# Interleaving the first two weight products behind a norm, k tile by k tile, in a four-layer transformer kernel

### Which function is being tuned?

```python
hl = modulate(rms_norm(x_lat, norm1_g[l]), sh1, sc1)
pa, q, k, v, pc = project(hl, P, rope)          # h @ w_in; pc is split into conv's a and g
a, g = jnp.split(pc, 2, axis=-1)
y = dwconv(a * jax.nn.sigmoid(g), P["conv_w"], P["conv_b"])
...
h2 = modulate(rms_norm(x_lat, norm2_g[l]), sh2, sc2)
gt = dwconv(h2 @ P["w_gate"], P["ffn_conv_w"], P["ffn_conv_b"])
x_lat = x_lat + g2 * ((jax.nn.silu(gt) * (h2 @ P["w_val"])) @ P["w_down"])
```

### What was edited?

Behind six norms (the mixer norm of layers 0 and 1, the feed-forward norm of all four layers) the first two products are taken together: for each k tile, three matmuls of the first product into one bank and three of the second into another. Both products then end together. The splits that belonged to the second product's place stand at the pair's second half. The stages that consume the feed-forward's second product are put two beats later.

```diff
+    def pair(self, first, second, then, also):
+        assert GI[second] == GI[first] + 1
+        for part in range(2):
+            self.order.append(("pair", GI[first], part))
+            self.beat()
+        self.after += [iter(then), iter(also)]
...
-    for i in range(2):
-        w.product(("conv_g", layer, i), [[("conv_gate", layer, i)]])
-        w.product(("conv_a", layer, i), [[("conv_in", layer, i)]])
+    w.pair(("conv_g", layer, 0), ("conv_a", layer, 0), [[("conv_gate", layer, 0)]], [[("conv_in", layer, 0)]])
+    w.product(("conv_g", layer, 1), [[("conv_gate", layer, 1)]])
+    w.product(("conv_a", layer, 1), [[("conv_in", layer, 1)]])
...
-            w.product(("gate", layer, j), apart(("act", layer, j), ("act_taps", layer, j), idle=gap - 1))
-            w.product(("value", layer, j), apart(("hid", layer, j), ("hid_split", layer, j), idle=gap - 1))
+            gate = apart(("act", layer, j), ("act_taps", layer, j), idle=gap - 1)
+            value = apart(("hid", layer, j), ("hid_split", layer, j), idle=gap - 1)
+            if j == 0:
+                w.pair(("gate", layer, j), ("value", layer, j), gate, [[], []] + value)
+                continue
+            w.product(("gate", layer, j), gate)
+            w.product(("value", layer, j), value)
...
+    def pair(gi, part):                      # TensorE
+        grps = GROUPS[gi:gi + 2]
+        if part == 0:
+            m.pair_banks = [bank_for(*grp.key, small=0) for grp in grps]
+        ks = parts_of(grps[0], part)
+        for k in ks:
+            for grp, bank in zip(grps, m.pair_banks):
+                q.wait_ge(*at("lo", grp.split))
+                _, lo = m.weights(grp)
+                hi, n = m.high(grp), width_of(grp)
+                z_hi, z_lo = activations(grp, grp.k0 + k)
+                mm(bank[:, 0:n], hi[:, k, :], z_hi, start=part == 0 and k == ks[0], stop=False)
+                mm(bank[:, 0:n], hi[:, k, :], z_lo, start=False, stop=False)
+                i = mm(bank[:, 0:n], lo[:, k, :], z_hi, start=False, stop=part == 1 and k == ks[-1])
+                if part == 1 and k == ks[-1]:
+                    i.then_inc(*products.inc("group", GI[grp.key]))
...
+    def pair(gi, part):                      # ScalarE and VectorE
+        for t in SPLITS_AT[gi + part]:
+            split(t)
...
+    def pair(gi, part):                      # SyncE
+        product(gi + 1, part)
```

More of the change, by code:

```diff
@@ L1016, in head_values @@
         ins.then_inc(*sums.inc("head_values", layer, n))
-    stages = dict(start=start, product=product, norm=norm, final=final, qk_sum=qk_sum, qk_norm=qk_norm, qk_rot=qk_rot, conv_mean=conv_mean,
+    stages = dict(start=start, product=product, pair=pair, norm=norm, final=final, qk_sum=qk_sum, qk_norm=qk_norm, qk_rot=qk_rot, conv_mean=conv_mean,
                   conv_sums=conv_sums, conv_norm=conv_norm, gmlp=gmlp, att_scores=att_scores, att_turn=att_turn, att_values=att_values,
@@ L1344, in branch_out @@
         act(m.h_hi_r[:, j, 0:T], m.half[3 * (j % 2)], ACT.Copy).then_inc(*made.inc("y_high", layer, j))
-    stages = dict(start=start, product=product, norm=norm, final=final, lam=lam, row=row, conv_gate=conv_gate, qk_raw=qk_raw,
+    stages = dict(start=start, product=product, pair=pair, norm=norm, final=final, lam=lam, row=row, conv_gate=conv_gate, qk_raw=qk_raw,
                   qk_root=qk_root, v_out=v_out, u_out=u_out, vg_out=vg_out, vg_norm=vg_norm, gmlp=gmlp,
@@ L1378, in product @@
         for t in SPLITS_AT[gi] if part == 0 else ():
+            split(t)
+    def pair(gi, part):
+        for t in SPLITS_AT[gi + part]:
             split(t)
@@ L1822, in branch_out @@
             *made.inc("y_low", layer, j))
-    stages = dict(start=start, product=product, mod=mod, norm=norm, final=final, lam=lam, conv_in=conv_in, tap=tap,
+    stages = dict(start=start, product=product, pair=pair, mod=mod, norm=norm, final=final, lam=lam, conv_in=conv_in, tap=tap,
                   conv_centre=conv_centre, conv_root=conv_root, conv_norm=conv_norm, qk_root=qk_root, qk_norm=qk_norm,
@@ L1958, in final @@
         q.wait_ge(*at("stored"))
-    stages = dict(start=start, product=product, params=load_next_params, rel=load_rel, final=final)
+    stages = dict(start=start, product=product, pair=pair, params=load_next_params, rel=load_rel, final=final)
     walk(order, stages)
```

### What did one profiled run look like?

The page is one execution under the profiler, slowest core; times in us unless marked ns, Lnnn a source line. Parts: engine busy times, 40 slices in busy tenths (PEclk is TensorE's granted clock), DMA queues, the critical chain, the costliest instruction groups (busy, mean ns, idle before and its releaser), DMA issues.

```text
span 2302.7 us, 30748 instructions
## 1 busy us (share of the span) xinstructions
PE 2039.5 (89%) x12376; PEld 1764.0 (77%) x12376; DVE 1524.4 (66%) x2742; ACT 904.7 (39%) x1515; POOL 277.0 (12%) x343
## 2 busy tenths in 40 slices
PE   4996568799999879877999998899999998899998
PEld 4784446587788668567899886768999886768998
DVE  3699658976687688778866475546446476546445
ACT  2333332333133143444454444524444444524443
POOL 0020000122122102001220110000220110000220
PEclk9998768899999989878999998999999999999999
DMA  8233103346765744335755342134555342134543
GB/s 319 83 137 119 46 28 116 139 169 211 263 236 202 243 173 138 109 134 193 263 184 176 133 153 77 66 127 168 187 182 183 120 151 92 65 128 151 188 170 133
DMA packets 70206, 354.29 MB, mean 154 GB/s; under 512 B 7472, under 2 KB 11952, under 8 KB 47536
## 3 DMA queue, kind: packets, MB, share of 16 engines
q1 hardware_dynamic: 43424, 255.32, 31.5%
q0 software_dynamic: 26640, 97.01, 11.9%
HBM read 351.24 MB, written 1.05 MB: 153 GB/s over the span
## 4 chain that ended last, share of the span: by engine, by line
PE 57%; DVE 29%; ACT 6%; DMA 5%; issue 3%; SPq 1%; DVEq 0%; POOL 0%
PE psum L801 15%; PE psum L802 14%; PE psum L803 14%; DVE sb_mod_scratch L1396 6%; DVE r_ring L1372 5%; DMA sb_modring<-w_modT 4%; PE psum L844 3%; PE psum L828 3%; ACT sb_hi L1037 2%; DVE sb_tmp L1492 2%; PE psum L750 2%; DVE sb_tmp L1437 1%; ACT sb_tmp L1311 1%; PE psum L859 1%; DVE sb_cols L1591 1%
## 5 line engine op out<-in xcount | busy, mean ns | idle before, releaser
L801 PE MATMUL psum<-r_h_hi,sb_hi 128*128 128x256 f32 (+1 forms) x2608 | 834.0, 320 | 35.2 <-DVE r_h_lo L1429 20.7
L1372 DVE TENSOR_TENSOR r_ring<-sb_ring,sb_hi 128x1024 fp32r<-128x1024 f32 (+3 forms) x490 | 555.1, 1135 | 434.4 <-ACT sb_hi L1037 433.9
L803 PE MATMUL psum<-r_h_hi,r_ring 128*128 128x256 f32 (+1 forms) x2608 | 808.9, 310 | 0.0
L802 PE MATMUL psum<-r_h_lo,sb_hi 128*128 128x256 f32 (+1 forms) x2480 | 765.3, 309 | 0.0
L1037 ACT ACTIVATE sb_hi<-sb_ring 128x1024 fp32r<-128x1024 f32 (+3 forms) x490 | 477.8, 976 | 623.0 <-PE psum L803 554.9
L801 PEld LDWEIGHTS psum<-r_h_hi,sb_hi 128*128 128x128 f32 x2608 | 501.8, 192 | 109.8 <-issue 49.9
L803 PEld LDWEIGHTS psum<-r_h_hi,r_ring 128*128 128x128 f32 x2608 | 503.1, 193 | 26.4
L802 PEld LDWEIGHTS psum<-r_h_lo,sb_hi 128*128 128x128 f32 x2480 | 479.6, 193 | 21.9
L1396 DVE SCALAR_TENSOR_TENSOR sb_mod_scratch<-sb_modring,sb_crow 128x1024 f32<-128x1024 f32 x224 | 287.6, 1284 | 68.4 <-DMA sb_modring<-w_modT 53.9
L801 PE MATMUL psum<-r_arena,sb_hi 128*128 128x256 f32 (+1 forms) x704 | 220.3, 313 | 13.5 <-DVE r_ring L1372 13.4
L803 PE MATMUL psum<-r_arena,r_ring 128*128 128x256 f32 (+1 forms) x704 | 218.4, 310 | 0.0
(11 more groups left out here) (239 smaller groups left out, 2138.7 us busy)
## 6 DMA issues: line engine op xcount, KB each, us to landing
sb_ring<-w_stream SPq DMA_DIRECT2D x176, 1024.0 KB, 4.8
sb_modring<-w_modT POOLq DMA_DIRECT2D x176, 512.0 KB, 3.7
sb_ring<-w_stream SPq DMA_DIRECT2D x64, 704.0 KB, 3.9
sb_arena<-w_mod SPq DMA_DIRECT2D x8, 512.0 KB, 12.8
sb_ring<-w_stream SPq DMA_DIRECT2D x4, 912.0 KB, 4.4
sb_ring<-w_stream SPq DMA_DIRECT2D x4, 768.0 KB, 4.1
sb_ring<-w_stream SPq DMA_DIRECT2D x4, 640.0 KB, 3.9
sb_mix<-w_modT POOLq DMA_DIRECT2D x4, 512.0 KB, 11.3
```

Source lines behind the costliest of these rows:

```text
L801: mm(m.now[:, 0:n], hi[:, k, :], z_hi, start=begin, stop=False)
L802: mm(m.now[:, 0:n], hi[:, k, :], z_lo, start=False, stop=False)
L803: i = mm(m.now[:, 0:n], lo[:, k, :], z_hi, start=False, stop=end)
L1372: tt(rounded, plain, m.high(grp).bitcast(F32), ALU.subtract).then_inc(*lows.inc("lo", t))
```

### How fast was the old version?

| | |
|---|---|
| median of 3 runs | 2301.49 us (2297.06 to 2306.57) |
| the profiled execution's own time | 2303.96 us |
| its span in the profile | 2302.7 us |
| mean granted TensorE clock | 0.933 |
| TensorE busy | 2039.5 us (89%) |
| VectorE busy | 1524.4 us (66%) |
| ScalarE busy | 904.7 us (39%) |
| GpSimd busy | 277.0 us (12%) |
| chain that ended last | TensorE 57%, VectorE 29%, ScalarE 6%, DMA 5% |

### What was predicted before the run?

The prediction took VectorE's making of activations to pace TensorE behind each norm; gains of 5, 7 and about 2.5 us, summed as 15, less 5 given back left 10 us net: 2291 us, range 2283 to 2300.

### Faster or slower?

The kernel needs nearly the same time, 0.33% less.

| | before | after |
|---|---|---|
| median | 2301.71 us (17 runs) | 2294.25 us (2289.54 to 2302.82, 17 runs) |
| the profiled execution's own time | 2303.96 us | 2293.54 us |
| its span | 2302.7 us | 2292.2 us |
| mean granted clock | 0.933 | 0.932 |
| TensorE, VectorE, ScalarE busy | 2039.5, 1524.4, 904.7 us | 2032.7, 1525.4, 903.5 us |

The ratio after to before is 0.9967, with a 95% interval of 0.9957 to 0.9976: faster by 0.33%, about 7.5 us. The two profiled executions are 10.5 us apart in span, more than the medians are.

A forecast was written before the change was run, and what follows sets the result against it.

The forecast's parts named there:

- What bounds the place: Behind each norm, TensorE consumes activations as fast as VectorE makes them; the second product, moved into the norm, can be won.
- The three starts that it gave as successive k tiles: First layer's feed-forward: k tiles' first matmuls start at 425.80, 429.36 and 431.18 us, two VectorE halves apart.
- The gain of each pair set between two bounds: Last layer: 0.8 us if the clock rises as before, about 2.5 if sooner; first layer: 2.8 and 5 us.
- the 15 forecast: Sum of the gains behind all six norms, 15 us, before anything given back.
- its terms 5, 7 and 2.5: 5 us for three norms like the last layer's, 7 for the first layer's two, about 2.5 for the second layer's mixer.
- 1.6 us each: Gain taken for each of three norms like the last layer's feed-forward norm, between bounds of 0.8 and about 2.5 us.
- 4.3 us for 3.7: The 3.7 us is the gain taken for each of the first layer's two norms, between bounds of 2.8 and 5.
- The upper bound of 5 us: First layer's norms: the larger gain per norm, if denser work raises the clock sooner, 5 us.
- Half of the first two mixers' gain is lost: Mixers of the first two layers: VectorE is nearly full, so about half of their gain is lost.
- The later splits cost little: After a pair, the weight split starts only when both products end; its 2.55 us chain fits just under a 2.83 us product.
- The predicted 10 us net: Whole kernel: 15 us gained less 5 us given back, 10 us net.
- the 5 us taken off: Allowance for late splits, modulation work moved later and half the first two mixers' gain lost, 5 us.

### Why was the prediction right in size and wrong in several steps?

**The main cause.** Behind six norms the second product no longer waits for its turn: its matmuls run while VectorE still makes the k tiles, and fill the gaps that the first product left. The first 48 matmuls (the first two products of 24 each) took, from the start of the first to the start of the 49th, without the pair in two profiles and with it in three:

| norm | before, us | all pairs, us | mean shorter by |
|---|---|---|---|
| layer 0 mixer | 18.08, 18.86 | 14.75, 14.75, 14.75 | 3.7 |
| layer 0 feed-forward | 18.08, 18.08 | 13.76, 13.77, 13.77 | 4.3 |
| layer 1 mixer | 15.95, 16.93 | 14.75, 14.74, 14.75 | 1.7 |
| layer 1 feed-forward | 9.70, 9.88 | 7.90, 7.44, 7.88 | 2.1 |
| layer 2 feed-forward | 8.83, 8.89 | 8.01, 8.42, 8.49 | 0.6 |
| layer 3 feed-forward | 8.90, 10.22 | 8.28, 8.36, 8.39 | 1.2 |

Together 13.6 us. The kernel gained 7.5 us over 17 runs (ratio 0.9967, 0.9957 to 0.9976), and in two repeats the medians were 8.7 and 7.4 us apart (ratios 0.997 and 0.9974).

**What bounds the place: right.** The prediction said that TensorE takes the k tiles as VectorE makes them, and that the second product is what can be won. The wait for normed tiles fell only from 20.7 to 14.5 us, but the product behind it was gone: behind layer 0's feed-forward norm the same VectorE work went with 6.00 of 6 us of TensorE busy in the second window instead of 4.79. Two details of it were off. The three starts that it gave as successive k tiles leave out one at 427.53 us, and VectorE is not idle during a pair, as it said further on: it was busy for 5.79 and 5.49 us of two windows of 6 us.

**The gain of each pair set between two bounds, one with TensorE's clock rising as late as before and one with it rising sooner: in the sum nearly right, in its parts not.** The sum was 13.6 us for the 15 forecast (its terms 5, 7 and 2.5 add up to 14.5). The clock did rise sooner behind layer 0's mixer norm (the steps became fast 3.6, 4.8 and 5.3 us after the first matmul instead of 10.9 and 12.7 us), and behind layer 1's feed-forward norm (4.8, 3.8 and 4.6 us instead of 7.3 and 7.7 us); behind layer 1's mixer norm less so (13.0, 9.3 and 13.0 us instead of 13.9 and 16.1 us). Behind the feed-forward norms of layers 2 and 3 it did not (5.0 to 6.1 us, against 5.4 to 5.6 us and once 8.6 us), and there the pairs gave 0.6 and 1.2 us where 1.6 us each was said. Behind layer 0's feed-forward norm the moment does not matter for the gain: with the other four pairs alone the clock rose there after 3.6 and 5.4 us and the 48 matmuls, one product after the other, still took 18.08 us. What was won there, 4.3 us for 3.7, is the overlap with VectorE. The upper bound of 5 us was too high, since it left six matmuls to do from the last k tile on. The last two k tiles come so close together that twelve were left: the seventh began 10.9 us after the first matmul, and 12 steps of 0.235 us lead to 13.7 of the 13.8 us.

**Half of the first two mixers' gain is lost, as VectorE is nearly full: wrong.** The rest of layer 0's mixer took 327.37 and 326.76 us before, 327.10, 326.63 and 327.12 us with all pairs. Nothing was returned. In layer 1's mixer the rest took 192.31 and 189.71 us before and 191.8 to 192.1 us after, within what two profiles of equal code differ by.

**The later splits cost little: right in three places, wrong in three.** The third product followed the pair without a gap behind the feed-forward norms of layers 0, 2 and 3 (in layer 0 at 435.75, then 435.98 us). Behind the mixer norms it waited for its split, 0.8 us in layer 0 and 1.3, 2.1 and 1.3 us in layer 1, where before it waited for nothing: the split stands on ScalarE behind the table load and exponential of the attention's `lam` stage, and the second product had covered them. This wait is inside the 14.75 us of the table, and it is what makes them equal to 0.01 us: where the matmuls ran faster, TensorE waited longer (12.6 and 2.1 us in one profile, 13.5 and 1.3 us in the others). Behind layer 1's feed-forward norm the rope tables stand right behind the norm on VectorE and ScalarE, and the next splits behind the tables. From the norm to the first product that needs such a split passed 20.39 us without and 20.38 us with the pair; TensorE waited 6.4 us for it instead of 4.6. That pair gave nothing, although its own stretch was shorter by 2 us. Together these waits are 3.9 of the 4.6 us by which TensorE's wait for splits rose over the whole kernel in the first profiles (20.7 to 25.3 us).

**What was not seen: a pair also moves the modulation work.** It takes two beats out of the list by which all other work is dealt out. With only four of the six pairs in place (both mixers, feed-forwards of layers 2 and 3) the time was unchanged (ratios 1.0, 0.9985 to 1.0014, and 0.9998 in another run), and with only the other two as well (1.0002, 0.9987 to 1.0016, and 1.0), although their stretches were shorter by 7.2 us (3.7, 1.7, 0.6 and 1.2) and 4.3 us. In both, the rest of layer 1's mixer took 3.4 to 6.4 us longer (194.6 and 197.4 us with four pairs, 194.4 and 194.5 us with two, instead of a mean of 191.0). By these numbers four pairs have 0.8 to 3.6 us left and two pairs 0.8 us, which runs with an uncertainty of 3 us can't tell from nothing. With all pairs the three ahead of this place take out six beats, a whole number of turns of the modulation, and the mixer keeps its length. A part of the gain in the full change, up to most of it, thus hangs on a coincidence of the list. In the four-pair kernel a modulation product of 1.23 us stands on VectorE ahead of a reciprocal that TensorE waits for, and the wait is 3.38 us in both profiles; in the kernel before and with all pairs it stands behind it, and the wait is 2.04 us in all five. That shows one such wait; that the shift explains the whole 3.4 to 6.4 us was read from the list, and no run moved the modulation alone.

**What stays open.** 13.6 us less the 2 us at the rope tables leaves 11.5 us, and the medians show 7.5. The profiled executions themselves lie 11.2 us apart in span (2302.7 and 2302.2 us before; 2292.2, 2289.0 and 2292.7 us with all pairs). Both of those of the kernel before were slower than the median of their runs (2303.96 against 2301.71 us, 2303.54 against 2299.83 us), and the three of the full change a little faster than theirs (by 0.7, 1.9 and 0.6 us). So the missing 4 us may be no loss of the change but the choice of executions that were profiled; in which stages the others differ was not recorded. That 11.2 is so near 11.5 us is partly chance: layer 2's mixer, which has no pair, was 2.4 us shorter with all pairs, and layer 3's 1.3 us longer. A first idea, that layer 0's down stages return the 4 us, is not borne out: they took 148.99 and 151.91 us in two profiles of the kernel before, and 154.14, 148.76 and 148.86 us in three of the full change. With half of each modulation load left out the pairs were worth 13.5 us, too uncertain (6 to 7 us to either side) to settle it.

The predicted 10 us net thus came out near the 7.5 measured, inside the range, and partly by luck: the 5 us taken off stood for a loss in the mixers that did not come, and what was lost was lost behind the rope tables or is not accounted for.

### What carries over to other kernels?

Where a producer paces a matrix product tile by tile, interleaving a second product that needs the same tiles hides all of it that the low clock leaves room for. The denser work can also bring the clock up sooner, but it did so clearly behind only two of the six norms here: take the gain with the clock rising as before as the sure part. Look, on the engines that prepare the product after the pair, for what stands ahead of its operands; if that ends last, the gain, or a part of it, only lengthens a wait. And where one list deals out all work by beats, merging two entries moves everything beside them: look at what then stands in the tightest stage, and measure parts of a change with that moved back, as the parts need not add up.

### What did the runs show of the hardware?

Dense 256-column matmuls at a granted clock of 1.00 ran at one of three rates, and a rate held through a layer's feed-forward: 118.27, 119.62 or 120.96 us for the same 1,008 matmuls, with no gap between them; equal code took 119.62 us in one execution and 118.27 us in another. The 512-column ones showed no such rates: 112.46 us in every profile. Two such layers at the next rate are 2.7 us, and the mixers of layers 2 and 3, whose own order of work the change leaves alone, took 320.9 to 324.6 and 321.2 to 324.4 us from norm to norm. That is as large as half of this change's gain, so single profiles of two kernels can't be subtracted stage by stage without a second profile of each.

The moment when the clock rises behind a norm differs between executions of equal code, with gaps in TensorE's work or without. Behind layer 0's feed-forward norm the steps became fast 5.3, 3.6 and 3.6 us after the first matmul in three profiles with the products paired, and 9.0 and 7.2 us in two with one product after the other. The length of the stretch need not follow: paired it was 13.8 us each time, unpaired 18.08 us each time, and 18.08 us again in two profiles with four of the six pairs, where this norm is unpaired and the steps became fast after 3.6 and 5.4 us. Where another engine sets the end of a stretch, an earlier clock only lengthens TensorE's waits.
